# The tensor engine's program for eight experts: a loop of seven written out in line

**Profiler page.** The page is one execution under the profiler, slowest core; times in us unless marked ns, Lnnn a source line. Parts: engine busy times, 40 slices in busy tenths (PEclk is TensorE's granted clock), DMA queues, the critical chain, the costliest instruction groups (busy, mean ns, idle before and its releaser), DMA issues. The chain is left out here.

```text
span 1927.7 us, 48937 instructions
## 1 busy us (share of the span) xinstructions
PE 1835.5 (95%) x22206; PEld 1194.2 (62%) x22206; DVE 538.5 (28%) x1076; ACT 344.4 (18%) x616; POOL 44.9 (2%) x58
## 2 busy tenths in 40 slices
PE   8999998899999999998799899999999999999997
PEld 6877895799997877886634335343353533435344
DVE  7475355454526285353200000000000000000012
ACT  2132221344421232320201001010010100110011
POOL 0000000000000000000000000000000000000000
PEclk9989999999999989998699999999999999999999
DMA  8422005344442421006299999999999999999993
GB/s 346 133 91 88 3 3 221 142 175 170 164 170 109 134 91 67 3 3 251 89 371 387 355 397 368 379 391 359 394 373 389 382 369 399 352 387 391 404 425 114
DMA packets 77149, 474.20 MB, mean 246 GB/s; under 512 B 9745, under 2 KB 11953, under 8 KB 64729
## 3 DMA queue, kind: packets, MB, share of 16 engines
q1 hardware_dynamic: 72224, 451.27, 60.8%
q0 software_dynamic: 4416, 18.65, 3.1%
q10 hardware_dynamic: 304, 1.08, 0.1%
HBM read 462.87 MB, written 10.25 MB: 245 GB/s over the span
## 5 line engine op out<-in xcount | busy, mean ns | idle before, releaser
L475 PE MATMUL bank<-ring,arena 128*32 128x448 f32 (+2 forms) x11680 | 902.0, 467 | 24.8 <-issue 24.1
L475 PEld LDWEIGHTS bank<-ring,arena 128*32 128x32 f32 (+1 forms) x11680 | 381.3, 111 | 523.0 <-issue 410.3
L475 PE MATMUL bank<-arena,ring 128*128 128x280 f32 (+2 forms) x1856 | 431.6, 393 | 18.7 <-DVE arena L1980 7.8
L475 PEld LDWEIGHTS bank<-arena,ring 128*128 128x128 f32 (+1 forms) x1856 | 338.9, 191 | 98.6 <-issue 22.5
L1355 ACT ACTIVATE arena<-bank 128x280 f32<-128x280 f32 (+11 forms) x343 | 149.9, 474 | 1036.2 <-PE bank L475 541.7
L475 PE MATMUL bank<-arena 64*64 64x64 f32 (+17 forms) x4688 | 161.2, 234 | 11.8 <-ACT arena L1355 5.4
L475 PEld LDWEIGHTS bank<-arena 64*64 64x64 f32 (+8 forms) x4688 | 136.8, 132 | 38.5 <-issue 25.9
L2378 DVE TENSOR_TENSOR arena<-arena,bank 128x448 f32<-128x448 f32 x48 | 26.9, 616 | 358.0 <-PE bank L475 358.0
L475 PE MATMUL bank<-h_hi,fw_hi 128*128 128x280 f32 x352 | 104.0, 295 | 5.1 <-DVE h_lo L2253 5.1
L475 PE MATMUL bank<-h_lo,fw_hi 128*128 128x280 f32 x352 | 103.5, 294 | 0.0
L475 PE MATMUL bank<-h_hi,w_lo 128*128 128x280 f32 x352 | 103.2, 293 | 0.0
(11 more groups left out here) (249 smaller groups left out, 1015.1 us busy)
## 6 DMA issues: line engine op xcount, KB each, us to landing
ring<-estream_dram SPq DMA_DIRECT2D x384, 896.0 KB, 6.9
ring<-wstream_dram SPq DMA_DIRECT2D x91, 1024.0 KB, 4.8
parts_dram<-zeros_dram POOLq DMA_DIRECT2D x1, 2112.0 KB, 13.7
s<-s_dram POOLq DMA_DIRECT2D x2, 1024.0 KB, 12.9
o_rw_dram<-s POOLq DMA_DIRECT2D x2, 1024.0 KB, 12.4
arena<-parts_dram POOLq DMA_DIRECT2D x2, 1024.0 KB, 12.0
x<-x_dram SPq DMA_DIRECT2D x2, 560.0 KB, 4.4
y_dram<-arena SPq DMA_DIRECT2D x4, 264.0 KB, 2.2
```

Of the source, the lines that this page charges most:

```text
L475: return nc.tensor.matmul(out, lhsT, rhs, start=start, stop=stop, **k)
```

**Timings so far.**

| | before |
|---|---|
| median of three runs | 1934.53 us (1931.21 to 1939.25) |
| the profiled execution, its own time | 1929.73 us |
| its span in the trace | 1927.7 us |
| TensorE (PE) busy | 1835.5 us, 95% of the span |
| VectorE, ScalarE busy | 538.5 us, 344.4 us |
| mean granted TensorE clock | 0.97 |
| weights of the experts | 384 transfers of 896 KB, median 6.9 us to landing |
| instruction queue q8 | 187 packets, 3.06 MB |

**Task.**

```python
def swiglu(h, w1, w3, w2):
    return (jax.nn.silu(h @ w1) * (h @ w3)) @ w2

def moe_ffn(h, w_router, w1, w3, w2):        # D_MODEL 1024, D_EXPERT 3584, 8 experts, top 2, float32
    logits = (h @ w_router).astype(jnp.float32)
    top_v, top_i = lax.top_k(logits, TOP_K)
    gates = jax.nn.softmax(top_v, axis=-1)
    combine = jnp.sum(jax.nn.one_hot(top_i, N_EXPERTS, dtype=jnp.float32) * gates[..., None], axis=-2)
    out = jnp.zeros_like(h)
    for e in range(N_EXPERTS):
        out = out + combine[..., e:e + 1] * swiglu(h, w1[e], w3[e], w2[e])
    return out
```

**Patch.** In the first pass, whose expert numbers are known when the program is built, TensorE's body for experts 0 to 6 is emitted seven times in a row, and its waits compare with constants. Further passes keep the loop. No other engine's program is touched, and the matmuls, their order and their operands are the same.

```diff
 def one_pass(p, i0):
 
                 list_slots(i0)
                 turn_gathered(i0)
-                with pe.Fori(0, E - 1) as e:
-                    expert(e + i0)
+                if isinstance(i0, int):
+                    for e in range(E - 1):
+                        expert(i0 + e)
+                else:
+                    with pe.Fori(0, E - 1) as e:
+                        expert(e + i0)
                 expert(i0 + (E - 1), p)
                 combine_last(p)
```

**Effect.** The edit saved 1.7% of the run time.

| | before | after |
|---|---|---|
| median | 1932.87 us (4 runs, 1926.66 to 1939.25) | 1900.49 us (4 runs, 1898.09 to 1902.15) |
| ratio | | 0.9825, 95% interval 0.9806 to 0.9845 |
| span of the profiled execution | 1927.7 us | 1900.2 us |
| TensorE busy | 1835.5 us | 1831.8 us |
| instruction queue q8 | 187 packets, 3.06 MB | 176 packets, 2.88 MB |

A forecast was written before the change was run, and what follows sets the result against it. TensorE was taken to bound the eight experts. Losing six idle pieces (24 us) and the slower matmuls behind five returns (8.5 us) saves about 33 us, giving 1902 us, range 1894 to 1912 us.

The forecast's parts named there:

- The jump costs the pause: TensorE between experts: each loop return costs an idle piece, 24.2 us in six, all lost when written out.
- six pieces of "issue": Idle pieces in TensorE's chain, one per return to the loop's start, 24.2 us together; none between experts 6 and 7.
- The clock: Matmuls behind five of six returns: lowered granted clock, 45.76 against 44.07 us, so about 8.5 us more gain.
- The weights as a limit: Expert weight transfers might hold back the gain: 388 GB/s needed, 424 moved in the last expert, little room.
- the ring: Slots for expert weights, 48 per expert; if they ran dry in places, some of the 8.5 us would go first.
- Straight code as a stall of its own: Code of seven experts fetched beside saturated DMA engines might stall each expert, say 6 us instead of 4.
- The case for "slower": Fetching straight code stalls each expert longer than a jump, giving about 1948 us; chance of slower 0.02.

**Why the prediction was right.**

**The main cause, stated outright.** Written out, TensorE's program for experts 0 to 6 no longer jumps back six times, and each jump had stopped TensorE for 3.5 to 5.0 us, 24.1 us in all, because the code at its target was not at hand. The matmuls behind the six stops took another 10.0 us, mainly because TensorE ran below its full clock for some microseconds behind five of them. The median fell from 1932.87 to 1900.49 us, ratio 0.9825 (0.9806 to 0.9845).

**The jump costs the pause: right, and shown.** The prediction read the six pieces of "issue" between experts (idle time in which the profile shows no wait) as the price of the jump, since the boundary with no jump, between experts 6 and 7, had none, and sized them at 24.2 us. With the loop run as two trips of three experts each, so with one return left and the waits of these six experts still computed in registers, the kernel took 1910.02 us and paused once, 3.90 us, at the return alone; the other boundaries ran as in the written-out program. The saved register instructions, a rival that the prediction did not name, are worth nothing that the trace shows.

**What in the jump costs it.** Inside the written-out program, taken forward jumps over one empty instruction made no pause, and jumps over a whole expert's program made 3.50, 8.89 and 4.03 us. So the time goes into fetching code that is not at hand. The instruction queue agrees: it carried 187 packets with six returns, 179 with one, 183 with the three long jumps, 176 with none. In each of the six pauses of the kernel before, one of its packets of 16 KB began and landed, and TensorE went on 1.66 to 1.80 us after the landing. On average such a pause is 1.38 us until the fetch begins, 0.94 us of fetch and 1.70 us from its landing to the next matmul; what fills the last part, no run shows. The pause of 8.89 us holds two such fetches, one behind the other. The Trainium skill, "Runtime: NRT & Kernel Launch", section "Instruction fetch mechanics", says that code is fetched ahead strictly in sequence and that a taken branch to a page outside the two that are held has to wait for its fetch; these runs agree. "Advanced Engine Details and Errata", section "Control Flow Timing", of the Trainium skill gives about 51 and 108 ns for the branches themselves; the short jumps, with no pause to be seen, don't contradict that, while the far ones cost thirty times the longer of the two and more. With half the bytes of the experts' weights moved, the pauses were still 3.38 us on average, against 4.02, and what shrank was the time until the fetch begins, 0.22 us in place of 1.38; the fetch itself took longer, 1.36 us. But the DMA engines' busy share was still 0.85 ahead of a return and 0.99 in the pause, so it is not settled that this is queueing beside the weights.

**The clock: right in kind, a little small.** The prediction added 8.5 us, 1.7 for each of five returns, from the difference between 45.76 us for the matmuls behind most returns and 44.07 us behind the one where the clock had not dropped. The trace bears out its reading of the clock: 0.58 to 0.71 in the first 3 to 4 us behind five returns, 1.00 behind the one of 44.07 us. The two traces give 10.0 us. Without any jump the same matmuls take 43.87 us, so the 44.07 us taken for the undisturbed time still had 0.2 us too much, and one of the five stretches was 46.17 us. That the clock is the cause, and not the jump, was shown by pauses without a jump: six waits for GpSimd put into the written-out program, 26.8 us in all, in straight code, brought the granted clock to between 0.52 and 0.65 in the next 3 us, between the levels of 1.2 and 2.4 GHz, and the matmuls behind the last of them to 45.77 us.

**The weights as a limit: the reserve held.** The prediction feared that the ring would run dry at 388 GB/s, and took the 424 GB/s of the last expert as a sign of room. While experts 1 to 6 run, the DMA engines now move 396 to 401 GB/s at a busy share of 1.00 to 1.01, experts 0 to 6 follow one another at 113.25 to 113.31 us, and no wait for weights is listed.

**Straight code as a stall of its own: did not come.** The case for "slower" was that seven experts' code would have to be fetched as it runs, beside busy DMA engines. All six boundaries run through, and fewer instruction packets are fetched than with the loop, 176 in place of 187. Its price of about 1948 us was also loosely added up: six stalls of 6 us in place of six pauses of 4 us make about 1946 us.

**The size.** The forecast, 1902 us, took the earlier median of 1934.53 us and 33 us off it; the measured 1900.49 us is 32.4 us below the before of four runs. In the traces the experts' part gained 34.3 us. The part ahead of the experts, the same code, ended between 957.67 and 964.35 us in the traced executions, a spread of 6.7 us; that the forecast came within 2 us of the median is in part luck.

**What to carry to other kernels.**

A piece of "issue" that comes back once per trip at the loop's edge, and is missing where the program runs straight on, is the price of the far jump, and its length times the number of returns is the first part of the gain of writing the loop out. The loop's body here is some 1,500 matmuls long; what a return costs in a loop whose code is short was not tested. Add the slower matmuls behind each pause, sized from a stretch of the same matmuls without a pause, 24.1 and 10.0 us here. Before counting on it, look whether the transfers can feed the faster engine: here they went from about 380 to about 399 GB/s at a busy share of 1.00, with a little room left, as the last expert ran at 424.

**What was not expected of the hardware.**

A taken forward jump over one empty instruction was free, one over some 1,500 matmuls cost 3.50 to 8.89 us, as much as a return or more. Whether the clock drops behind a pause is not a matter of its length alone: in the kernel with half the weights the clock fell to 0.68 behind a pause of 3.14 us and stayed at 1.00 behind pauses of 3.27 us. Moving half the bytes by half the partitions left the DMA engines' busy share at 0.85 ahead of a return and at 0.99 in the pause. And a pause does not end with the fetch: in the kernel before, TensorE's next matmul began 1.66 to 1.80 us after the 16 KB of code had landed.
